# Spreading a gate's two rows over all partitions: TensorE products and ScalarE copies in place of broadcast transfers

**Profiler page.** One profiled execution on the slowest core, in us unless ns is written; L12 is line 12 of the kernel. 1 busy time (PEld: TensorE's weight loads), 2 busy tenths in 40 slices (PEclk: granted clock), 3 DMA queues, 4 the chain that ended last, 5 costly groups with the idle time before them and its releaser, 6 DMA issues.

```text
span 1688.1 us, 18209 instructions
## 1 busy us (share of the span) xinstructions
PE 1587.0 (94%) x6671; PEld 654.3 (39%) x6716; DVE 690.1 (41%) x1361; ACT 263.6 (16%) x706; POOL 106.1 (6%) x192
## 2 busy tenths in 40 slices
PE   5999999999999999999999899899999899988998
PEld 2455555544434444443332332333233233233322
DVE  2113132113245893443444335444434434544444
ACT  2004221112133000011101101110110111011010
POOL 1022100100020100000000000000000000000000
PEclk8999999999999999999999999999999999999999
DMA  9993643535199765599999999999999999999995
GB/s 394 420 384 124 231 193 108 223 112 217 53 369 410 275 264 247 202 363 426 425 428 427 429 428 427 427 428 429 426 425 426 427 427 423 428 426 428 421 428 240
DMA packets 60526, 581.94 MB, mean 345 GB/s; under 512 B 9129, under 2 KB 10121, under 8 KB 16105
## 3 DMA queue, kind: packets, MB, share of 16 engines
q1 hardware_dynamic: 53120, 557.34, 79.8%
q0 software_dynamic: 6064, 23.22, 3.6%
q10 hardware_dynamic: 1296, 0.77, 0.2%
HBM read 584.06 MB, written 7.05 MB: 350 GB/s over the span
## 4 chain that ended last, share of the span: by engine, by line
PE 67%; DMA 18%; DVE 4%; issue 2%; ACT 1%; SPq 0%; POOL 0%; ACTq 0%
PE bank L1304 23%; DMA ring<-in_w 17%; PE bank L1052 13%; PE bank L1031 7%; PE bank L1214 7%; PE bank L1337 3%; DVE r L1800 2%; PE bank L926 2%; PE bank L1139 2%; PE bank L1263 2%; PE bank L1200 1%; PE bank L1114 1%; PE bank L1122 1%; PE bank L1319 1%; PE bank L1071 1%
## 5 line engine op out<-in xcount | busy, mean ns | idle before, releaser
L1304 PE MATMUL bank<-ring,r 128*64 128x512 f32 x1920 | 466.6, 616 | 45.1 <-DMA ring<-in_w 44.9
L1304 PEld LDWEIGHTS bank<-ring,r 128*64 128x64 f32 x1920 | 129.1, 139 | 300.6 <-issue 300.6
L1052 PE MATMUL bank<-ring,r 128*128 128x384 f32 (+1 forms) x672 | 240.7, 517 | 0.0
L2020 DVE TENSOR_TENSOR bank<-bank,r 128x512 f32<-128x512 f32 x180 | 126.0, 700 | 262.8 <-PE bank L1214 262.8
L1337 PE MATMUL bank<-ring,mod_row 128*64 128x512 f32 x896 | 195.6, 594 | 8.0 <-ACT mod_row L1553 7.9
L1031 PE MATMUL bank<-ring,r 128*128 128x512 f32 x384 | 170.0, 595 | 0.0
L1052 PEld LDWEIGHTS bank<-ring,r 128*128 128x128 f32 x672 | 126.3, 190 | 102.7 <-issue 43.2
L1214 PE MATMUL bank<-r 128*128 128x512 bf16 x495 | 137.7, 382 | 7.1 <-issue 7.0
L2022 DVE TENSOR_TENSOR r<-r,bank 128x512 f32<-128x512 f32 x180 | 123.8, 688 | 6.2
L1337 PEld LDWEIGHTS bank<-ring,mod_row 128*64 128x64 f32 x896 | 75.2, 137 | 118.7 <-issue 108.5
L1214 PEld LDWEIGHTS bank<-r 128*128 128x128 bf16 x540 | 38.0, 97 | 167.4 <-DVE r L2022 97.4
(11 more groups left out here) (283 smaller groups left out, 1237.8 us busy)
## 6 DMA issues: line engine op xcount, KB each, us to landing
ring<-in_w SPq DMA_DIRECT2D x180, 2048.0 KB, 17.4
ring<-in_w_mod SPq DMA_DIRECT2D x64, 1024.0 KB, 11.7
ring<-in_w_first SPq DMA_DIRECT2D x32, 1024.0 KB, 25.8
ring<-in_w SPq DMA_DIRECT2D x18, 1024.0 KB, 9.3
ring<-in_w_o SPq DMA_DIRECT2D x16, 1024.0 KB, 6.6
r<-mod_d POOLq DMA_DIRECT2D x8, 1024.0 KB, 8.4
ring<-in_w_aq SPq DMA_DIRECT2D x8, 768.0 KB, 11.3
ring<-in_w_bq SPq DMA_DIRECT2D x8, 768.0 KB, 12.9
```

The source lines that it names most:

```text
L1052: mm = pe.matmul(acc[acc_of(a)][:, 0:w], h_t[:, k, t * P:(t + 1) * P], wu[:, j, :], start=(k == 0), stop=(k == KD - 1))
L1304: mm = pe.matmul(ps[64 * c:64 * c + 64, :], xg_t[:, j, 64 * c:64 * c + 64], big_cut(slot_of(u), (8, 512))[:, j % 8, :], start=(j == 0), st ...
L2020: v.tensor_tensor(ps[:, :], ps[:, :], g2b[:, min(t, 1), cols], ALU.mult).then_inc(strip_scaled, 1)
```

**Timings so far.**

- median of 3 runs: 1689.63 us (1689.2 to 1691.83)
- profiled execution: 1689.92 us, its span 1688.1 us
- PE busy: 1587.0 us, 94% of the span
- ACT busy: 263.6 us, 16%
- DMA packets: 581.94 MB, mean 345 GB/s
- share of the chain that ended last: PE 67%, DMA 18%, DVE 4%

**Computes.**

```python
sh1, sc1, g1, sh2, sc2, g2 = adaln(cond, lp["w_mod"], lp["b_mod"])      # six rows of 2048, one set for each of two conditions
x = x + g1 * mixer(modulate(rms_norm(x, g_attn), sh1, sc1))
x = x + g2 * hier_moe(modulate(rms_norm(x, g_ffn), sh2, sc2))           # 32 experts, top-2 inside the top group

# in hier_moe, for blocks of tokens of one expert e:
y = (silu(xblk @ w1[e]) * (xblk @ w3[e])) @ w2[e]                        # w1, w3: 2048 x 512, w2: 512 x 2048, f32
```

**Patch.** GpSimd loads each of the two rows as four strips of 512 numbers, to partitions 0, 32, 64, 96 (and 1, 33, 65, 97), just ahead of the first gather. TensorE multiplies each strip with a column of the constant `fold` (1 where the partition modulo 32 equals the condition) read as a 2 x 128 matrix, four products for each condition: the first four after twelve of the sixteen W3 steps of the first pair, the other four after the sixteenth. ScalarE copies the four banks to `g2b`, for each condition. The banks are those of the first pair's output, and two of them take the second half of the next pair's transposes, which so waits for the copies.

```diff
@@ tiles
-        g2b = r3_at(0, 2, D)
+        g2b, g2_rows = r3_at(0, 2, D), r3_at(8192 + 2048, 512)
@@ semaphores: bias_full is renamed row_spread, ge_out is renamed act_spread
@@ TensorE, turn_next
                 if backs:
                     pe.wait_ge(back_read, m * BACKS + BACKS)
+                else:
+                    pe.wait_ge(act_spread, 1 + 8)
                 turn_x(1)
@@ TensorE, a new function
+            def spread_g2(c):
+
+                if c == 0:
+                    pe.wait_ge(g2_in, 2 * 16)
+                    pe.wait_ge(tab_ready, 1)
+                else:
+                    pe.wait_ge(act_spread, 1 + 4)
+                for q in range(4):
+                    mm = pe.matmul(y_ps[q][:, :], K("fold")[32 * q:32 * q + 2, c:c + 1].to_broadcast([2, P]),
+                                   g2_rows[32 * q:32 * q + 2, :], start=True, stop=True)
+                mm.then_inc(row_spread, 1)
@@ TensorE, the first pair's W1 and W3 products
+                    if (w, j) == (1, 11):
+                        spread_g2(0)
+            spread_g2(1)
             turn_next(-1, backs=False)
@@ ScalarE, front
                 e.activation(act, h1_ps[:, :], ACT.Silu).then_inc(sg_ready, 1)
+                if m < 0:
+                    for c in range(2):
+                        e.wait_ge(row_spread, 2 + c)
+                        e.wait_ge(extra_free, 2)
+                        for q in range(4):
+                            e.activation(g2b[:, c, q * 512:(q + 1) * 512], y_ps[q][:, :], ACT.Copy).then_inc(act_spread, 1)
@@ VectorE, ahead of the loop
-            v.wait_ge(g2_in, 2 * 16)
+            v.wait_ge(act_spread, 1 + 8)
@@ GpSimd
             g.wait_ge(tab_ready, 1)
+            g.wait_ge(row_out, 4 * 32)
+            for c in range(2):
+                g.dma_start(g2_rows[c:P:32, :], mod_d[G2, c].rearrange("(q n) -> q n", q=4)).then_inc(g2_in, 16)
             after(g.tensor_copy(gat_now[:], row_tab[:, 1:2]))
             gather()
-            g.wait_ge(row_out, 4 * 32)
-            g.wait_ge(extra_free, 2)
-            for c in range(2):
-                g.dma_start(g2b[:, c, :], mod_d[G2, c].partition_broadcast(P)).then_inc(g2_in, 16)
```

More of the change, by code:

```diff
@@ L604, in build @@
         lg_taken = sem("lg_taken")
-        cols_in, brow_full, brow_ready, bias_full, bias_ready, wr_scaled = (sem(n) for n in (
-            "cols_in", "brow_full", "brow_ready", "bias_full", "bias_ready", "wr_scaled"))
+        cols_in, brow_full, brow_ready, row_spread, bias_ready, wr_scaled = (sem(n) for n in (
+            "cols_in", "brow_full", "brow_ready", "row_spread", "bias_ready", "wr_scaled"))
         xa_ready, shift_cols_in, ge_done, first_at, pick_full, rank_taken = (sem(n) for n in (
@@ L610, in build @@
         extra_free, strip_scaled = sem("extra_free"), sem("strip_scaled")
-        ge_in, ge_out, re_in, re_out = sem("ge_in"), sem("ge_out"), sem("re_in"), sem("re_out")
+        ge_in, act_spread, re_in, re_out = sem("ge_in"), sem("act_spread"), sem("re_in"), sem("re_out")
         oh_ready, rank_full, vals_ready, tab_full, tab_ready = (sem(n) for n in (
@@ L984, in spread_row @@
                                    bias2[32 * c:32 * c + 1, c, :], start=True, stop=True)
-                mm.then_inc(bias_full, 1)
+                mm.then_inc(row_spread, 1)
             def fold_g2():
@@ L1572, in _ @@
             e.wait_ge(ge_in, 1)
-            e.activation(g_s, g_s, ACT.Exp).then_inc(ge_out, 1)
+            e.activation(g_s, g_s, ACT.Exp).then_inc(act_spread, 1)
             e.wait_ge(re_in, 1)
@@ L1734, in spread_bias @@
             def spread_bias():
-                v.wait_ge(bias_full, 1)
+                v.wait_ge(row_spread, 1)
                 for c in range(2):
@@ L1983, in _ @@
             pair_weight = weight.rearrange("p (t k) -> p t k", k=TOP_K)
-            v.wait_ge(ge_out, 1)
+            v.wait_ge(act_spread, 1)
             after(v.tensor_reduce(gsum, g_s, AX, ALU.add))
```

**After the run.** About level: a run takes 0.21% more time than it did.

The changed kernel takes 1693.21 us (median of 22 runs, 1690.91 to 1698.57) where the kernel before takes 1689.64 us (22 runs): ratio 1.0021, 95% interval 1.0014 to 1.0027, some 3.6 us slower. The forecast was 1688.4 us.

A forecast was written before the change was run, and what follows sets the result against it. Bound by the weight stream: 4.9 us of broadcasts removed and about 4 us of delay, against 4.6 us of queue, gain 0.6 to 3 us; taking 1.2 us, it predicted 1688.4 us, range 1684.6 to 1693.0 us.

The forecast's parts named there:

- what bounds the kernel: From before the change to the end of the expert-pair loop: bound by the weight stream at about 427 GB/s.
- the products overlap: New TensorE products: two groups of four in separate row strips overlap and cost 2 us together.
- the way to the other side that I named as the strongest: Products run serially, 3.5 us a group: delay 9 us, stream loses 4.4 us, 1694.0 us; slower by over 0.2% given 0.16.
- the delay: First W2 products start about 4 us later, through the added products, copies and hand-overs.
- the first late unit: Unit issued after SyncE's 16.4 us wait; its 11.6 us landing split into 4.9 own bytes, 2 latency, about 4.6 queue.
- only about 4.6 us of queue stood before it: Queue ahead of the unit SyncE issues after its wait: about 4.6 us, from which the removal takes 4.9 us.
- the stream then gains 0.6 us: Weight stream after SyncE's wait: 4.6 us of queue less 4 us of delay leaves 0.6 us of gain.
- or up to 3 us because the gather fills part of the gap: While the queue runs dry, the gather fills part of the gap, so the stream gains up to 3 us.
- the loop behind it ... passes that on: Loop over expert pairs stays stream-bound and passes on the gain, taken as 1.2 us.
- The 2 us of latency that I took: Part of the late unit's 11.6 us landing: some 2 us, estimated from 1,024 KB units landing in 4.6 us at least.

**Why the prediction was wrong: the queue's cushion was 2 us and not 4.6 us.**

The main cause: ahead of the loop, SyncE waits 16.4 us for a slot that TensorE's first W2 products free, and the removed broadcasts were part of what the DMA queues worked on meanwhile. Without them, and with the wait 3.6 us longer, the queues moved 235 instead of 428 GB/s for 15 us, which is 6.8 us of stream; a second dip of 1.6 us followed. Together that is 8.3 us lost for 4.9 us saved. With the transfer removed and no work added the kernel took 1688.39 us against 1689.85 us; with the work added and the transfer kept, 1692.13 us; with both, 1693.21 us against 1689.64 us.

- **Right for the loop as a whole, not for its start: what bounds the kernel.** I took the stretch and the loop behind it to be bound by the weight stream. A ledger of its bytes gives +3.4 us and the runs give +3.6 us, and over the whole loop TensorE waits 44 us for weights. But from 773 to 881 us TensorE has no such wait in the changed kernel: there it sets the pace, and the queues starve.
- **Right: the products overlap.** I forecast 2 us for both groups by overlapping row strips. The trace shows 1.07 and 1.11 us of the chain, against 3.5 us a group if run one after another. The Trainium skill's "TensorEngine Tiling (Array Packing)", section Tiling Modes, has four tiles of 32 x 128 for row tiling; the trace agrees, with 1.14 us from the first to the last of a group of four. So the way to the other side that I named as the strongest, serial products, is not what happened, and that its 1694.0 us lies near the measured time is luck.
- **Right: the delay.** Forecast about 4 us, measured 3.64 us: 2.2 us of products, 1.1 us of waiting for the copies, the rest in hand-overs.
- **Right, and misleading: the first late unit.** This is the 2 MB weight transfer that SyncE issues at the end of its long wait. By the forecast's sum (4.6 us of queue less 4 us of delay) it lands 0.6 us earlier than before. Issued at about 780.9 us, it landed 7.2 us later, at 788.1 us; before it was 776.3 + 11.6 = 787.9 us. Less the 0.95 us by which this execution was late ahead of any changed instruction, that is some 0.7 us earlier. The stream did not gain by it.
- **Wrong: "only about 4.6 us of queue stood before it", and with it "the stream then gains 0.6 us".** The term that failed is the cushion: how long the queues can do without a new transfer and lose nothing. I took it from the landing time of one unit, 11.6 us less its own 4.9 us and 2 us latency. The bytes say 1.7 to 2.2 us in the changed kernel and in four variants of it, in which the unit was issued 0 to 6.9 us late. With 2 us in place of 4.6 the sum is 4.9 + 3.6 - 2.0 = 6.5 us lost in the gap, and the saving is gone already.
- **Wrong: "or up to 3 us because the gather fills part of the gap".** The gather that fell into the gap is 0.34 MB, 0.8 us of stream, and its bytes had to be moved before as well. The gap of the changed kernel was not filled: from 778 to 780 us the queues moved nothing.
- **Wrong: "the loop behind it ... passes that on".** It adds a loss of its own. In the loop's first pass TensorE frees two units every 9.7 to 10.5 us (SyncE issued them at 795, 805, 816 and 826 us), which the queues move in 9.8 us. Before, they had a backlog to live on; now they dip to 405 GB/s from 810 to 845 us. All four variants show the dip, at 404 to 408 GB/s, also the one with the transfer removed and no work added: 1.3 to 1.6 us once the backlog is gone.

Counted in bytes, the queue was shorter than the landing time suggested. These are the ring's bytes up to the issue of the late unit, before (776.32 us) and after (780.91 us, when all that had been issued ahead of it was moved), and what GpSimd's queue still moved before, from 776.32 us to the landing (packets, MB, share of 16 engines):

```profile
q1 hardware_dynamic: 25857, 182.48, 59.6%
q1 hardware_dynamic: 25904, 182.99, 59.1%
q0 software_dynamic: 241, 1.02, 21.7%
```

So 0.51 MB of the ring and 1.02 MB of GpSimd's queue were still to be moved when the late unit was issued, 3.6 us at 427 GB/s and not 4.6. Not all of that is cushion. In the dry queue of the changed kernel the unit's first packet moved at 781.86 us, 1.0 us after its issue, and the backlog has to last that long. The other 0.6 us down to the measured 2.0 is probably the rate that falls before the queue is empty (an estimate, by subtraction).

The rest of the landing time was not queue. In the kernel with the transfer removed and no work added, the late unit landed 7.2 us after its issue where it was 11.6 us, 4.4 us sooner. By the bytes only some 2.3 us were won: the ring had moved the same 185.4 MB at 785.5 us before, 9.2 us after the issue, and at 782.8 us there, 6.9 us after it. A likely reading is that a unit has landed when the slowest of the 16 DMA engines has brought its share, and that the others are then already at the next unit. The Trainium skill's "DMA: Bandwidth & Descriptors", section Queues, rings and completion order, says that a copy is split over up to 16 engines with a ring each, and that completion isn't in the order of issue across them. These landings fit that, but no run here looks at a single engine.

The 2 us of latency that I took are borne out: in a dry queue a unit of 4.9 us landed 7.2 us after its issue, 2.3 us more, 1.0 us of it ahead of the first packet. The Trainium skill's "DMA: Bandwidth & Descriptors", section Anatomy of one DMA — SWDGE (gpsimd) path, states a fixed cost of about 2.0 us for a transfer on GpSimd's path. SyncE issued this one, and the trace has 2.3 us for it.

**What to carry to other kernels.**

Before taking bytes out of a saturated stream, look for the longest wait of the queue that feeds it. If the bytes lie in that wait, they fill it, and removing them opens a gap as soon as the backlog is gone: here 4.9 us of transfer were worth 0.9 us by the bytes and 1.5 us by the medians (interval 0.7 to 3.5 us) even with nothing added. Work that replaces a transfer must not stand ahead of the instruction that frees the next slot, since once the queue is dry each microsecond there costs about one (with four more copies in the way the first late unit was issued 3.3 us later still, and the kernel took 2.8 us more). Judge a queue's backlog by bytes moved in stretches, in both kernels, and not by the landing time of one transfer, which here overstated it more than twofold.

**What the runs showed of the hardware that was not expected.**

- Four f32 products with two contraction rows each, in four row strips and four banks, 512 columns wide, took 1.14 us together; sixteen full-height instructions of the same width take 6.95 us, 0.43 us each, and such a group would need eight of them, 3.5 us. The row of the groups in the kernel after, TensorE, 760 to 776 us (both groups, two instructions a product):

```profile
L1256 PE MATMUL bank<-r,cst 2*128 2x512 f32 x16 | 2.3, 639 | 0.0
```

- TensorE kept its full clock (2.4 GHz) over the 1.1 us that it waits in the changed kernel, and was granted 0.50 of it (1.2 GHz) from 772 to 774 us, after the 3.04 us of waiting in the kernel with four of the copies made twice. The eight transposes behind the wait took 1.68 us instead of 1.17, and the delay of the first late unit came to 6.9 us where 3.6 + 2.1 = 5.7 us were due.
- A queue loses rate before it is empty. With the transfer kept and the work added, the rate fell to 369, 295 and 205 GB/s in the three microseconds from 778 to 781 us, with the 16 DMA engines busy 0.89, 0.72 and 0.50 of the time on average.
